# Own-token products of a hybrid SSM and attention block: other columns on each half of the partitions, without the split into high and low parts

**Trace summary.** The page is one execution under the profiler, slowest core; times in us unless marked ns, Lnnn a source line. Parts: engine busy times, 40 slices in busy tenths (PEclk is TensorE's granted clock), DMA queues, the critical chain, the costliest instruction groups (busy, mean ns, idle before and its releaser), DMA issues.

```text
span 522.6 us, 6580 instructions; the slowest of 8 cores (517.3 to 522.6 us)
## 1 busy us (share of the span) xinstructions
PE 473.0 (91%) x2490; PEld 323.0 (62%) x2498; DVE 311.6 (60%) x502; ACT 235.9 (45%) x406; POOL 9.9 (2%) x17
## 2 busy tenths in 40 slices
PE   7999699999979999999999999999999999886662
PEld 7778367889857877768778887877743434221110
DVE  1758875753696697888887989899854230000102
ACT  5745633656554574665755556674622021110101
POOL 0600000000000000000000000000000000000000
PEclk8999799999988999999999999999999999999998
DMA  8963354296543243261542797353369999999992
GB/s 228 324 197 95 108 161 156 86 276 188 150 152 82 89 157 118 98 184 42 163 120 82 243 338 260 105 192 112 122 217 332 333 351 316 332 343 327 325 329 73
DMA packets 28623, 103.26 MB, mean 198 GB/s; under 512 B 3296, under 2 KB 3584, under 8 KB 28592
## 3 DMA queue, kind: packets, MB, share of 16 engines
q1 hardware_dynamic: 28016, 101.58, 60.2%
q10 hardware_dynamic: 304, 0.59, 0.5%
q0 software_dynamic: 272, 0.67, 0.5%
HBM read 102.56 MB, written 0.26 MB: 197 GB/s over the span
## 4 chain that ended last, share of the span: by engine, by line
PE 59%; DVE 17%; DMA 16%; ACT 5%; issue 2%; SPq 0%; DVEq 0%; ACTq 0%; another core or an unknown queue 0%
PE bank L1323 18%; DMA raw<-in_weights 15%; PE bank L1326 8%; PE bank L1358 6%; PE bank L1385 5%; DVE wlo L842 4%; PE bank L1349 4%; DVE grp L1074 3%; PE bank L1390 3%; PE bank L1531 2%; PE bank L1567 2%; PE bank L1401 1%; PE bank L1417 1%; PE bank L1581 1%; PE bank L1544 1%
## 5 line engine op out<-in xcount | busy, mean ns | idle before, releaser
L842 DVE TENSOR_TENSOR wlo<-raw,whi 128x1024 fp32r<-128x1024 f32 x93 | 112.3, 1218 | 28.9 <-ACT whi L524 28.9
L524 ACT ACTIVATE whi<-raw 128x1024 fp32r<-128x1024 f32 x93 | 95.9, 1055 | 38.2 <-PE bank L1390 29.3
L1323 PE MATMUL bank<-h_hi,whi 128*128 128x512 f32 x232 | 94.0, 405 | 1.0 <-ACT whi L524 0.9
L1323 PE MATMUL bank<-h_lo,whi 128*128 128x512 f32 x232 | 91.3, 394 | 0.0
L1074 DVE SCALAR_TENSOR_TENSOR grp<-bank,vec,grp 128x511 f32<-128x511 f32 (+2 forms) x72 | 53.8, 747 | 25.5 <-ACT grp L667 23.8
L1326 PE MATMUL bank<-h_hi,wlo 128*128 128x512 f32 x232 | 57.4, 389 | 0.0
L1323 PEld LDWEIGHTS bank<-h_hi,whi 128*128 128x128 f32 x232 | 44.1, 190 | 13.5 <-DVE h_lo L854 2.5
L1323 PEld LDWEIGHTS bank<-h_lo,whi 128*128 128x128 f32 x232 | 44.1, 190 | 8.5
L1326 PEld LDWEIGHTS bank<-h_hi,wlo 128*128 128x128 f32 x232 | 43.5, 188 | 9.1
L1358 PE MATMUL bank<-raw,uf 128*64 128x512 f32 x128 | 34.5, 616 | 15.2 <-DMA raw<-in_weights 14.8
L667 ACT ACTIVATE grp<-bank,vec 128x512 f32<-128x512 f32 x24 | 18.7, 778 | 58.8 <-PE bank L1326 58.8
(11 more groups left out here) (251 smaller groups left out, 657.1 us busy)
## 6 DMA issues: line engine op xcount, KB each, us to landing
raw<-in_weights SPq DMA_DIRECT2D x189, 512.0 KB, 10.0
x_all<-in_x SPq DMA_DIRECT2D x4, 512.0 KB, 8.0
cst<-in_consts POOLq DMA_DIRECT2D x1, 438.0 KB, 8.6
x_own<-in_x ACTq DMA_DIRECT2D x1, 256.0 KB, 9.1
g_final<-in_g_final ACTq DMA_DIRECT2D x1, 256.0 KB, 10.6
out<-xn SPq DMA_DIRECT2D x1, 256.0 KB, 2.9
w<-in_w POOLq DMA_DIRECT2D x1, 192.0 KB, 9.7
vec<-in_vec SPq DMA_DIRECT2D x1, 112.0 KB, 9.5
```

Of the source, the lines that this page charges most:

```text
L524: A(w_hi[:], where[:], ACT.Copy).then_inc(whi_ready, 1)
L842: V.tensor_tensor(w_lo[:], arrival(i)[0][:], w_hi[:].bitcast(F32), ALU.subtract).then_inc(wlo_ready, 1)
L1323: T.matmul(acc(p)[:], w_hi[:, k * P:(k + 1) * P], part[:, k, :], start=(k == 0 and n == 0), stop=False)
```

**Starting point.**

- time, median of 3 runs: 525.78 us (525.72 to 526.1)
- the profiled execution's own time: 524.46 us
- its span, slowest core: 522.6 us
- TensorE busy: 473.0 us (91%)
- VectorE busy: 311.6 us (60%)
- ScalarE busy: 235.9 us (45%)
- weight transfers: 189 x 512 KB
- mean DMA rate over the span: 198 GB/s

**Computes.**

```python
h = rms_norm(x, g_norm_mix)
proj = h @ w_in                                  # 1024 -> z, xbc, dt, q, kv, gates
z, xbc, dt_raw, q, kv, att_g, mix_g = jnp.split(proj, SPLIT_POINTS, axis=-1)
xbc = jax.nn.silu(causal_dwconv(xbc, conv_w, conv_b))
xs, bm, cm = jnp.split(xbc, ...)                 # 8 groups, 4 heads of 64 in each
y = ssd_chunked(xs, dt, a, bm, cm) + d_skip[..., None] * xs
y = rms_norm(y * jax.nn.silu(z), g_ssm_norm)     # per group
y_ssm = y @ w_ssm_branch                         # 2048 -> 1024
...
o = gate_c * o_c + gate_s * o_s + gate_w * o_w   # compressed, selected, window attention
y_att = o @ w_attn_branch                        # 1024 -> 1024
g_ssm, g_att = jnp.split(jax.nn.sigmoid(mix_g), 2, axis=-1)
x = x + (g_ssm * y_ssm + g_att * y_att) @ w_o
h = rms_norm(x, g_norm_mlp)
x = x + jnp.square(jax.nn.relu(h @ w_up)) @ w_down   # 1024 -> 4096 -> 1024
return rms_norm(x, g_norm_final)
```

**Patch.** Every own-token chunk is now used straight in float32, also the 40 ahead of the last phase. Each partition half of the output holds the same 64 tokens but other columns: even blocks of 128 columns above, odd blocks below. A chunk is four products of a 64-column stationary with 256 moving columns, and nothing has to be added between the halves. The elementwise operations behind them work on 128 partitions at half the length (z, the gates, q, `fall`, `near`, y, the mix, the residual, the MLP, the output). Sums over a token's columns get a product with `sum_rows`. The ring has 14 places and there are 37 in all. The attention branch's eight chunks are loaded and used in groups 5 and 6, four in each; the SSM branch is normed in three batches of groups and turned in that order. `h_own` is one float32 tile, the halo is a view of the split h. The final x and gain are loaded in group 4.

```diff
-RING, MORE, MID, LATE, FREED = 8, 2, 8, 2, 13
+RING, MORE, MID, LATE, FREED = 14, 1, 7, 1, 14
...
+    for g in range(GROUPS):
+        i = I_GRP + G_STEP * g
+        att = [I_ATT[b][k] for b, k in ATT_ORDER[4 * (g - 5):4 * (g - 5) + 4]] if 5 <= g < 7 else []
+        order += [i, i + 1, i + 2, i + 3] + att[:2] + [i + 4, i + 5, i + 6] + att[2:] + [i + 7]
+    order += [I_SSM[b][k] for b, k in SSM_ORDER]
+    return order + list(range(I_WO, CHUNKS))
...
-            def own_part(i, to, st, k0, start, stop):
-
-
-                n, w_hi, w_lo = split(i)
-                for m, part in enumerate((w_hi, w_lo)):
-                    pe.wait_ge(wlo_ready if m else whi_ready, n + 1)
-                    for k in range(2):
-                        mm = T.matmul(to[:], st[:, k0 + k, :, :].rearrange("p a t -> p (a t)"), part[:, 512 * k:512 * k + 512],
-                                      start=(start and m == 0 and k == 0), stop=(stop and m == 1 and k == 1), skip_group_check=True)
-                mm.then_inc(chunk_done, 1)
-
-            def own_direct(i, to, whole, k0, start, stop):
+            def own_chunk(i, to, st, k0, start, stop):
+
 
                 where, loaded, count = arrival(i)
                 pe.wait_ge(loaded, count)
                 for k in range(2):
-                    mm = T.matmul(to[k * OWN:(k + 1) * OWN, :], whole[:, k0 + k, :], where[:, 512 * k:512 * k + 512],
-                                  start=start, stop=stop, skip_group_check=True)
+                    cols = where[:, 512 * k:512 * k + 512].rearrange("p (j e c) -> p j e c", e=2, c=P)
+                    for e in range(2):
+                        mm = T.matmul(to[e * OWN:(e + 1) * OWN, :].rearrange("p (j c) -> p j c", c=P), st[:, k0 + k, :], cols[:, :, e, :],
+                                      start=(start and k == 0), stop=(stop and k == 1), skip_group_check=True)
                 mm.then_inc(chunk_done, 1)
...
             def y_part(g):
...
                 for t in range(4):
-                    half = slice(OWN * (t % 2), OWN * (t % 2) + OWN)
-                    mm = T.matmul(bank[2][half, 0:GW], cbt[:, t, :], xw[:, t, :], start=(t < 2), stop=(t >= 2))
-                mm.then_inc(far_done, 1)
-                for h in range(HPG):
-                    mm = T.matmul(bank[2][0:OWN, GW + h * HD:GW + (h + 1) * HD], near[:, h, :], xo[:, h * HD:(h + 1) * HD],
+                    for e in range(2):
+                        T.matmul(bank[2][e * OWN:(e + 1) * OWN, 0:P], cbt[:, t, :], xw[:, t, e * P:(e + 1) * P],
+                                 start=(t == 0), stop=(t == 3), skip_group_check=True)
+                for r in range(2):
+                    mm = T.matmul(bank[2][:, P + r * HD:P + (r + 1) * HD], near[:, r, :], xo[:, r * HD:(r + 1) * HD],
                                   start=True, stop=True)
                 mm.then_inc(y_done, 1)
...
-            def residual(b, p, lows, base, scale):
-
-                cols = slice(512 * b, 512 * b + 512)
-                dve.wait_ge(low_copied, lows)
-                V.scalar_tensor_tensor(x1[:, cols], acc(p)[0:OWN, :], scale, base[:, cols], ALU.mult, ALU.add).then_inc(acc_read, 1)
-                dve.wait_ge(*read(p))
-                V.scalar_tensor_tensor(x1[:, cols], low_rows[0:OWN, :], scale, x1[:, cols], ALU.mult, ALU.add).then_inc(x1_ready, 1)
+            def residual(b, p, last, base, scale):
+
+                cols = slice(QTR * b, QTR * b + QTR)
+                dve.wait_ge(chunk_done, DONE[last])
+                V.scalar_tensor_tensor(x1[:, cols], acc(p)[:, 0:QTR], scale, base[:, cols], ALU.mult, ALU.add).then_inc(x1_ready, 1)
```

More of the change, by code:

```diff
@@ L83 @@
 I_LAST = I_GRP + G_STEP * GROUPS
+QTR = GW
+SSM_ORDER = [(0, 0), (0, 1), (0, 2), (0, 3), (1, 0), (1, 1), (1, 2), (1, 3),
+             (0, 4), (0, 5), (0, 6), (1, 4), (1, 5), (0, 7), (1, 6), (1, 7)]
+ATT_ORDER = [(b, k) for b in range(2) for k in range(4)]
 I_SSM = [[I_LAST + 16 * (k // 4) + 4 * b + k % 4 for k in range(8)] for b in range(2)]
@@ L90 @@
 CHUNKS = I_DOWN + 32
-K_ID, K_TRI, K_STRI, K_SUM = 0, 128, 256, 384
-K_MASK = K_SUM + OWN
-K_CM = K_MASK + S
+K_ID, K_TT, K_STRI, K_STRIBD, K_TRIBD, K_SUM = (P * n for n in range(6))
+K_CM = P * 6
 K_INV = K_CM + 32
 K_VALID = K_INV + 8
-K_N = K_VALID + 4
+K_MASK = K_VALID + 4
+K_N = K_MASK + S
 V_CW, V_CB, V_GMIX, V_GSSM, V_GMLP, V_PE = 0, 128, 160, 168, 184, 192
@@ L109, with in_order @@
 SIN_MAX = 3.1415925
-RING, MORE, MID, LATE, FREED = 8, 2, 8, 2, 13
+RING, MORE, MID, LATE, FREED = 14, 1, 7, 1, 14
 WARM = 12
 SPLITS = 3
-DIRECT = frozenset(range(I_LAST, CHUNKS))
-SPLIT = [i for i in range(CHUNKS) if i not in DIRECT]
-SPLIT_NUMBER = {i: n for n, i in enumerate(SPLIT)}
-def places():
[L127 to L134, removed]
+def in_order():
+    order = list(range(I_GRP))
+    for g in range(GROUPS):
[4 more added lines that the diff above has]
+    return order + list(range(I_WO, CHUNKS))
+ORDER = in_order()
+DONE = {i: n + 1 for n, i in enumerate(ORDER)}
+DONE_LAST = DONE[I_LAST - 1]
+UNITS = [I_SMALL, *I_CMP]
+UNITS += [i for i in range(I_KTOK[0], I_GRP) if i not in I_Q]
+UNITS += [I_GRP + G_STEP * g + n for g in range(GROUPS) for n in (0, 2, 4, 7)]
+SPLIT_NUMBER = {i: n for n, i in enumerate(UNITS)}
+N_GRP = SPLIT_NUMBER[I_GRP]
+def places():
+    queue, last, uses, found = list(range(RING)), {}, {}, {}
+    for n, i in enumerate(ORDER):
+        if n == DONE[I_GRP] - 1:
+            queue = [RING + m for m in range(MORE)] + queue
+        if n == DONE[I_GRP + 4 * G_STEP + 4] + RING + MORE:
+            queue = [RING + MORE + m for m in range(MID)] + queue
+        if n == DONE_LAST + RING + MORE + MID - 2:
+            queue = [RING + MORE + MID + m for m in range(LATE + FREED)] + queue
         place = queue.pop(0)
@@ L137, in places @@
         uses[place] = uses.get(place, 0) + 1
-        found.append((place, uses[place], last.get(place)))
+        found[i] = (place, uses[place], last.get(place))
         last[place] = i
@@ L276, in build @@
         seg_at = at[0]
-        seg = sb("seg", [OWN, HEADS, OWN])
+        seg = sb("seg", [P, 2 * GROUPS, OWN])
+        diag = sb("diag", [P, NT, P], offset=seg_at)
         zs_at = at[0]
-        zs = sb("zs", [OWN, D_INNER])
-        q_n = sb("q_n", [OWN, A_HEADS * HD], offset=zs_at)
-        q_r = sb("q_r", [OWN, A_HEADS * HD], offset=zs_at + 4 * A_HEADS * HD)
+        zs = sb("zs", [P, D])
+        q_n = sb("q_n", [P, 512], offset=zs_at)
+        q_r = sb("q_r", [P, 512], offset=zs_at + 4 * 512)
         tm_at = at[0]
-        tm = sb("tm", [P, 2 * D])
+        tm = sb("tm", [P, D])
+        yf = [sb(f"yf{i}", [P, KT, OWN]) for i in range(2)]
         blk = sb("blk", [P, 16, P], offset=tm_at)
[L285 to L290, removed]
+        yss = sb("yss", [P, GROUPS])
+        yrs = sb("yrs", [P, 2 * GROUPS])
+        y_junk = sb("y_junk", [P, P], offset=hidT_at)
+        x_own = sb("x_own", [P, 512], offset=hid_at)
         region = at[0]
@@ L307, in build @@
         xw = sb("xw", [P, 4, GW])
-        xo = sb("xo", [OWN, GW])
+        xo = sb("xo", [P, P])
+        xd = sb("xd", [P, P])
         cbt = sb("cbt", [P, 4, OWN])
[L310 to L314, removed]
+        cbm = sb("cbm", [P, P])
+        near = sb("near", [P, 2, P])
+        yt = sb("yt", [P, P])
+        z_th = sb("z_th", [P, QTR])
+        assert at[0] <= region + 24 * D, at[0] - region
         at[0] = prob_at = region + 24 * D
@@ L317, in build @@
         pT = [sb(f"pT{i}", [P, NT, P]) for i in range(2)]
+        mask = sb("mask", [P, S], offset=region + 24 * D)
         assert at[0] <= region_end, at[0] - region_end
         at[0] = region
-        mix = sb("mix", [P, D])
-        mix_part = sb("mix_part", [P, 512])
+        mix = sb("mix", [P, 512])
+        mix_part = sb("mix_part", [P, QTR])
         uf = sb("uf", [P, 4 * KT, OWN], offset=region)
         at[0] = region + 8 * D
-        x1 = sb("x1", [OWN, D])
-        xn = sb("xn", [OWN, D])
+        x1 = sb("x1", [P, 512])
+        x1g = sb("x1g", [P, 512])
+        xn = sb("xn", [P, 512])
+        n_junk = sb("n_junk", [P, 512])
         hf = sb("hf", [P, KT, OWN])
[L328 to L343, removed]
+        mf = sb("mf", [P, KT, OWN])
+        upc = [sb(f"upc{i}", [P, QTR]) for i in range(2)]
+        assert at[0] <= prob_at, at[0] - prob_at
+        more_at = [seg_at] + [kv_at + 4 * D * n for n in range(4)] + [prob_at, prob_at + 4 * D, pcT_at]
+        more_at += [fall_at]
+        more_at += [split_at + 4 * D * n for n in range(2 * SPLITS)] + [h_at + 4 * D * n for n in range(8)]
         assert len(more_at) == MORE + MID + LATE + FREED
@@ L404, in arrival, with split @@
             return raw[place], raw_loaded[place], 16 * uses
-        def split(i):
-            n = SPLIT_NUMBER[i]
-            return n, whi[n % SPLITS], wlo[n % SPLITS]
+        def split(n):
+            return whi[n % SPLITS], wlo[n % SPLITS]
         def acc(p):
@@ L444, in rope_halves, with half_columns, out_rows @@
```

(132 more changed lines are left out.)

619 lines of the change are left out of this document (314 added, 305 removed).

**Forecast.** The prediction took TensorE to bound the groups and weight transfers the end. Groups ending 12 us earlier, 19 us fewer transfers and a 2 us shorter tail sum to 33 us, so 493 us, range 481 to 505.

**Effect.** The edit saved 4.7% of the run time.

The kernel after takes 501.74 us (500.16 to 503.01, 4 runs) against 525.94 us (525.72 to 527.6, 4 runs), a ratio of 0.953 with a 95% interval of 0.949 to 0.957. That is inside the forecast range of 481 to 505 us, and 8.7 us above the forecast of 493. In a few executions of some experiments a die was disturbed (a time of 540 us and more); the ratios leave these executions out, and of the last experiment its two undisturbed times are given.

The account below looks back on a forecast made before the run.

Parts of the forecast that it names:

- TensorE sets the pace in the groups and the transfers set the end: Whole kernel: TensorE busy 34.37 of 35 us in the groups; behind them DMA share 1.00 at 336 GB/s.
- 12 fewer chunks are left behind the groups: Behind the groups: 70 chunks left to load after the change, 12 fewer x 1.56 = 19 us.
- the end of the groups before at 388.5 us: Kernel before: the phase of the eight groups ends near 388.5 us; after the change near 376.
- the products in the new form save 0.38 us a chunk: 40 split own-token chunks: 1.33 us each before, 0.95 in the new form, 40 x 0.38 = 15 us.
- less work on ScalarE and VectorE gives back perhaps 5 us: Group phase: each engine loses 40 splits, perhaps 5 of the 6.9 us of waits for the lower part go.
- the eight chunks take 7 to 8 us in the groups: Groups 5 and 6: the attention chunks moved there take 7 to 8 us back from the gain.
- TensorE stays just under the transfers in the tail: Behind the groups: PE alone would need 472 us, the last chunk lands near 482, so transfers still set the end.
- the work behind the last chunk is 2 us shorter: Tail behind the last chunk: half-length operations and no copies of lower rows, 2 us less.
- The rival of the forecast: Own-token products: no overlap between halves, 1.8 us a chunk, 128 x 0.9 us more, near 560 us; chance of slower 0.03.

Follow-up runs that it names:

- the last experiment: The kernel before, with VectorE making the lower part of one own-token chunk ahead of a copy and block work: 524.07 and 525.37 us.

**Why the range held, and why the forecast was 9 us too low.**

**The main cause.** The kernel got 24.2 us faster, and more than half of it comes from what is left to load behind the groups. There the weight transfers set the end: the DMA engines are full at 336 GB/s before and after, and a 512 KB chunk takes 1.56 us. (1) Eight attention chunks moved into groups 5 and 6, where the DMA engines had time left (their busy share before was 0.91 from 295 to 325 us, 0.51 from 325 to 356 and 0.25 from there to 380). With these alone put back, the kernel took 508.54 us instead of 501.74: they cost 6.7 us in the groups and save 12.0 behind them. (2) Four more places hold chunks ahead. With 33 places instead of 37 it took 508.98 us. With both undone it took 515.16 us, and the last chunk landed 129.1 us after the groups, as in the kernel before; after the change it is 110.6. (3) The remaining 10.0 us to the kernel before (525.2 in the same comparison) are 8.2 us ahead of the groups' end and 2 behind the last landing. Averaged over the eight cores, TensorE is idle (no product in the records) for 18.7 us up to the groups' end in the kernel before and for 10.7 us in the kernel with both undone, so the 8.2 us are, by their size, waiting that is gone. VectorE and ScalarE have 62 and 67 us less to do, of which the dropped splits are 48 and 40 us. How much of (3) the splits bring and how much the operations at half the length isn't separated by any run.

**That TensorE sets the pace in the groups and the transfers set the end: right.** TensorE is busy 35.00 of 35 us from 240 to 275 us after the change, and the DMA share is 1.01 from 440 to 480.

**That 12 fewer chunks are left behind the groups, 12 x 1.56 = 19 us: right.** The stretch between the groups' end and the last landing became 18.5 us shorter; undone alone, the eight chunks make 12.0 of it and the four places 5.7. The forecast put the end of the groups before at 388.5 us; on that core the last split product ends at 383.2, and what runs at 388.5 is already the SSM branch. As only differences enter the sum, this changed no term.

**That the products in the new form save 0.38 us a chunk, 15 us: this is the step that failed.** The forecast divided the sum of two rows, 27.1 and 26.2 us, by 40 chunks and took 1.33 us for the split form. Neighbouring products overlap in the records, and each row's busy time counts the overlapped part for itself: together the two rows cover 46.5 us, not 53.3. From start to start two split chunks of the kernel before take 2.03 us:

```profile
222.10 0.72 PE L1349 MATMUL bank<-whi,h_own 128*128 128x512 f32 x2
222.65 0.62 PE L1349 MATMUL bank<-wlo,h_own 128*128 128x512 f32 x2
223.12 0.63 PE L1349 MATMUL bank<-whi,h_own 128*128 128x512 f32 x2
223.58 0.61 PE L1349 MATMUL bank<-wlo,h_own 128*128 128x512 f32 x2
224.13 1.08 PE L1592 MATMUL bank<-xw,cbt 128*64 128x256 f32 x8
```

and two direct ones of the kernel after 1.78 us:

```profile
216.62 1.95 PE L1367 MATMUL bank<-raw,h_own 128*64 128x256 f32 x16
218.40 1.04 PE L1604 MATMUL bank<-xw,cbt 128*64 128x128 f32 x16
```

So the price of the direct form (0.95 us) was near its 0.89, and the price of the split form should have been 1.02: about 0.1 us a chunk, 4 us for 40. A kernel that split 31 chunks again took 517.8 us with the direct products and 516.15 with the old form of product (its stationary held 128 tokens of the high part, so its z and gates have other values): the old form was even 1.65 us faster. The Trainium skill's page "TensorE: Matmul & The Clock Gate" (section "Wait — 56ns, not 53.3ns?") gives 215.7 ns from start to start for products of 512 columns at the full clock; in the trace of the kernel before eight of them take 1.82 us from start to start, 0.228 each, where each has a stationary of its own. By the page's figure a split chunk of four would be 0.86 us, an estimate; the trace's 1.02 decides.

**That less work on ScalarE and VectorE gives back perhaps 5 us: too low.** The forecast counted the waits that name the lower part (6.9 us). With the attention chunks alone put back, the groups end 9.2 us earlier than before (372.7 against 381.9 us), and TensorE's idle time up to there is 8.9 us shorter (9.8 against 18.7), nearly all of the 9.2. Whether the dropped splits or the halved operations brought this isn't separated. That such work costs more than the waits that carry its name is shown by splitting 31 chunks again: with the direct products the kernel took 517.8 us against 508.98 with the same 33 places, 8.8 us more, and with the old products 516.15, 7.2 us more. There a split delays what stands behind it in VectorE's program, so that waits with other names grow too, and TensorE's clock falls at some of them: behind 0.79 us of waiting sixteen products took 5.12 us instead of 3.92. The forecast's two terms, 15 and 5 us, came to 20, and the 9.2 us are what the two measured together.

**That the eight chunks take 7 to 8 us in the groups: nearly right**, 6.7. The groups therefore end 2.5 us earlier, not 12. These 9.5 us are more than the whole miss of 8.7; the stretch behind the groups missed by another half microsecond (18.5 for 19), and against them the time fell by 24.2 us, 1.3 us more than the mean span of the profiled executions.

**That TensorE stays just under the transfers in the tail, and that the work behind the last chunk is 2 us shorter: right on seven of eight cores.** They end 7.3 to 7.4 us after their last chunk has landed, against 9.3 to 9.4 before. One core ends 9.0 us after it, with TensorE 1.7 us behind.

**The rival of the forecast, that the smaller products don't overlap between the halves and a chunk takes 1.8 us: excluded.** Two direct chunks take 1.78 us. Its price was also added up too low: 128 chunks x 0.9 us are 115 us, and on the forecast's own 472 us for TensorE that ends far above the 560 us it named.

**What stays open.** The kernel before lost its 9.2 us in other places than the kernel with the splits put back. Of the 9.2 us to the changed kernel with the attention chunks put back (means of the eight cores), 6.4 lie ahead of the first group's C products (145.7 against 139.3 us). From there to the last group's C products the two take 222.5 and 221.6 us, 0.9 apart, and the last stretch to the groups' end makes the other 1.9 us. The three steps from the first group to the fourth take 38.8, 34.4 and 34.4 us before and 37.3, 34.4 and 34.3 us with the attention chunks put back; with 31 chunks split again they take 38.8, 36.1 and 36.3 us. So the splits put back cost time in groups in which the kernel before, which had splits there too, lost none. They stood in two buffers and not three, and TensorE waited for both parts. The 8.8 us show what such work costs in this kernel, and not that the kernel before lost its time to the splits. Ahead of the first group are the eight q chunks, the products of `fall` and the block work, and no run put the q splits or the full-length operations back there. That the late products of `fall` (58.6 against 52.9 us) are not it by themselves is shown: with one split made earlier they came at 53.3 us, but the first group's C products at 146.6 us and the time stayed (524.07 and 525.37 us), as the wait moved to the next chunk.

**What to carry to other kernels.**

Where a stretch that computes has transfer time left and the next one is bound by transfers, work with its own weights belongs into the first: here it cost 6.7 us and gave 12.0, and each further place for a chunk gave nearly the time of a transfer, 1.4 of 1.56 us. Price a product by the distance from its start to the start of the next, not by dividing the busy time of rows that overlap. When work is taken off an engine that feeds TensorE, its worth isn't the waits that carry its name: look at what stands behind it in the same program, and at the clock after each wait. And an experiment that puts such work back shows what it costs there; compare the two kernels stretch by stretch before calling it the cause. A last wait is not a last landing: when an engine has fallen behind, transfers land that it no longer waits for.

**What the runs showed of the hardware that was not expected.**

In a stretch bound by transfers TensorE's granted clock can fall while the engine is busy about 70% of the time, late in the tail. Core 7 after the change, where TensorE is idle for about 3 of 10 us from 450 us on (columns as above):

```profile
470.00:480.00 10.00, 6.79 (x52) 2.91 (x48) 0.00 (x0) 0.00 (x0) 0.00 (x0) 1.00 1.02 336
480.00:490.00 10.00, 6.82 (x42) 3.45 (x44) 0.00 (x0) 0.00 (x0) 0.00 (x0) 0.83 0.93 312
485.35:491.70 6.35, 6.34 (x40) 3.32 (x40) 0.00 (x0) 0.00 (x0) 0.00 (x0) 0.73 0.64 259
```

The granted clock is 1.00 and then 0.83, a mean of its two levels of 2.4 and 1.2 GHz, and 42 instructions take as long as 52 did. The chain of that core:

```profile
464.69 20.62 DMA raw<-in_weights
...
485.35 6.34 PE bank L1367 x40
...
491.70 1.11 PE bank L1367 x8
```

From 485.35 us on TensorE works off six chunks without a wait (6.34 and 1.11 us), where most cores have one behind their last wait (1.11 us). That looks as if TensorE had become the slower one, but the transfers still run in this time (0.64 of the DMA engines, 259 GB/s): the last chunk lands at 491.66 us, and TensorE comes to it at 491.70. Its transfer had been issued at 471.0, before the clock fell. The core ends at 499.0 us, 7.3 us after the landing like the others, and the lower clock cost it nothing. The same holds with 33 places for the slowest core, with 508.1 us: five chunks behind its last wait at 495.5 us, and the last of them lands at 500.6.

In the kernel after, core 0 is the only one on which TensorE was the later of the two, at the lower clock:

```profile
core 0: us, PE busy (x) PEld busy (x) DVE busy (x) ACT busy (x) POOL busy (x), PEclk, DMA share, GB/s
483.04:487.00 3.96, 3.96 (x20) 2.25 (x22) 0.00 (x0) 0.00 (x0) 0.00 (x0) 0.50 0.09 36
487.00:489.70 2.70, 2.64 (x16) 1.26 (x12) 0.01 (x1) 0.00 (x0) 0.00 (x0) 0.63 0.00 0
```

Its last chunk lands at 486.8 us, but the four chunks from 483.04 us on take 6.63 us at the lower clock and end at 489.7. The core ends 9.0 us after the landing and not 7.3, so this cost it 1.7 us. At 495.8 us it is among the earlier cores, so the time of the kernel didn't suffer. In the kernel before all eight cores end 9.3 to 9.4 us after the last landing. No run here took the clock away as a cause.
